# Reordering the last round of a hybrid decoder layer: F, Q, I, V, U, ZB, ZA, with the last heads among the projections

**Trace summary.** One profiled execution on the slowest core, in us unless ns is written; L12 is line 12 of the kernel. 1 busy time (PEld: TensorE's weight loads), 2 busy tenths in 40 slices (PEclk: granted clock), 3 DMA queues, 4 the chain that ended last, 5 costly groups with the idle time before them and its releaser, 6 DMA issues.

```text
span 408.0 us, 9013 instructions; the slowest of 8 cores (401.8 to 408.0 us)
## 1 busy us (share of the span) xinstructions
PE 337.6 (83%) x2800; PEld 240.8 (59%) x2824; DVE 261.8 (64%) x631; ACT 268.1 (66%) x524; POOL 210.0 (51%) x183
## 2 busy tenths in 40 slices
PE   0189978488989889988999899999999999986580
PEld 0177865156765767576747674777568748753430
DVE  0348313577856787678767865879478857847850
ACT  2449686747881889279937794587749857684222
POOL 2220070433558148823882378518974893574454
PEclk9998789798999999999999899999999999999586
DMA  7999999964451644514352424301350320130322
GB/s 196 313 247 318 277 239 275 278 214 138 133 164 63 203 145 125 194 65 118 118 168 117 116 93 135 151 0 55 103 208 2 105 104 2 51 106 2 129 78 103
DMA packets 36913, 57.61 MB, mean 141 GB/s; under 512 B 2946, under 2 KB 20226, under 8 KB 36868
## 3 DMA queue, kind: packets, MB, share of 16 engines
q1 hardware_dynamic: 36868, 57.05, 45.1%
HBM read 43.15 MB, written 13.89 MB: 140 GB/s over the span
## 4 chain that ended last, share of the span: by engine, by line
PE 44%; DVE 16%; ACT 13%; issue 13%; DMA 6%; POOL 5%; SPq 1%; POOLq 1%; DVEq 1%; ACTq 0%
PE bank L308 18%; PE bank L453 9%; PE bank L330 9%; DVE bb L781 3%; DMA sza<-w_in 2%; DVE vrs L825 2%; ACT mixT L680 2%; DVE mixT L945 1%; DMA mixT<-w_out 1%; DVE xres L955 1%; SPq L1126 1%; DVE t L929 1%; POOL rso L1076 1%; DVE stat L812 1%; ACT Tt L544 1%
## 5 line engine op out<-in xcount | busy, mean ns | idle before, releaser
L308 PE MATMUL bank<-hT,w_in_sb 128*128 128x256 bf16 x1280 | 155.7, 280 | 4.6 <-DVE hT L760 1.2
L308 PEld LDWEIGHTS bank<-hT,w_in_sb 128*128 128x128 bf16 x1280 | 126.7, 101 | 25.7 <-issue 6.2
L330 PE MATMUL bank<-w_in_sb,hT 128*128 128x512 bf16 x264 | 63.5, 386 | 8.2 <-DVE w_in_sb L742 5.2
L453 PE MATMUL bank<-w_out_sb,mixT 128*128 128x512 bf16 x256 | 60.6, 385 | 4.9 <-DVE mixT L945 1.8
L1076 POOL TENSOR_TENSOR rso<-rso,mhalf 128x4 f32<-128x4 f32 x17 | 20.8, 1225 | 64.6 <-DVE rso L909 64.6
L330 PEld LDWEIGHTS bank<-w_in_sb,hT 128*128 128x128 bf16 x272 | 26.3, 99 | 40.0 <-issue 11.4
L1091 POOL TENSOR_TENSOR xres<-xres,gf_bc 128x1024 f32<-128x1024 f32 x17 | 45.9, 2702 | 4.7 <-ACT xres L687 4.7
L453 PEld LDWEIGHTS bank<-w_out_sb,mixT 128*128 128x128 bf16 x272 | 26.3, 99 | 33.1 <-issue 5.7
L635 ACT ACTIVATE vhat<-gv,vrs 128x512 bf16<-128x512 f32 x16 | 13.0, 812 | 34.5 <-DVE vrs L825 34.5
L955 DVE TENSOR_TENSOR xres<-bank,xres 128x512 f32<-128x512 f32 x34 | 23.3, 686 | 13.7 <-PE bank L453 13.5
L1110 POOL TENSOR_TENSOR mixT<-t,gu 128x512 bf16<-128x512 bf16 x16 | 18.7, 1168 | 23.7 <-DVE t L929 23.5
(11 more groups left out here) (156 smaller groups left out, 670.0 us busy)
## 6 DMA issues: line engine op xcount, KB each, us to landing
xin<-xp SPq DMA_DIRECT2D x16, 512.0 KB, 6.8
xres<-xp SPq DMA_DIRECT2D x16, 512.0 KB, 4.7
yp<-xres SPq DMA_DIRECT2D x16, 512.0 KB, 3.1
xres<-w_in SPq DMA_DIRECT2D x20, 256.0 KB, 9.1
s0buf<-s SPq DMA_DIRECT2D x16, 256.0 KB, 3.6
ss_o<-s0buf SPq DMA_DIRECT2D x16, 256.0 KB, 3.3
mixT<-w_in SPq DMA_DIRECT2D x8, 256.0 KB, 9.9
s0buf<-w_in SPq DMA_DIRECT2D x5, 256.0 KB, 11.2
```

Source lines behind the costliest of these rows:

```text
L308: mm = e.matmul(banks[bk][:, bl * 256:(bl + 1) * 256], w_in_sb[:, c, col:col + 128], hT[r % 2][:, c, :], start=(c == 0), stop=(c == 7))
L330: mm = e.matmul(banks[bk][:], src[:, c, :], w_in_sb[:, c, 512 * g:512 * g + 512], start=(c == 0), stop=(c == 7))
L453: mm = e.matmul(banks[bk][:], mixT[yo(i) % 2][:, c, :], w_out_sb[:, c, 512 * hf:512 * hf + 512], start=(c == 0), stop=(c == 7))
```

**Timings so far.**

| What | Value |
|---|---|
| Time, median of 3 runs | 409.42 us (409.14 to 409.58) |
| Profiled execution's own time | 410.8 us |
| Its span on the slowest core (core 6) | 408.0 us |
| Spans of the 8 cores | 401.8 to 408.0 us |
| TensorE matmul busy | 337.6 us, 83% of the span |
| ScalarE busy | 268.1 us, 66% |
| VectorE busy | 261.8 us, 64% |
| GpSimd busy | 210.0 us, 51% |
| TensorE share of the chain that ended last | 44% |

**Task.**

```python
h = rms_norm(x, norm_g)
proj = einsum('bld,de->ble', h, w_in)            # 1024 -> 3584
q, f, i, z_a, u, v, z_b = split(proj)            # seven groups of 512 columns
# group A: 4 heads of 128, recurrence over the tokens
forget = lb + (1 - lb) * sigmoid(f);  k = 1 - forget
o_a, s_new = hgrn2(silu(q), log(forget), k, i, s0)   # S_t = diag(f_t) S_(t-1) + k_t v_t^T
o_a = rms_norm(o_a) * silu(z_a)
# group B: 4 heads of 128, mixing of positions inside a chunk of 128
v_n = layer_norm(gelu(v))
o_b = gelu(u) * (causal(w_s) @ v_n + b_s) * silu(z_b)
out = x + concat(o_a, o_b) @ w_out               # 1024 -> 1024
y = rms_norm(out, final_norm_g)
# also returned: the last states, and v_n of the last chunk
```

**Modification.** Only the order of calls in the last round's lists changes, on all five engines; every operation, its shape and its waits stay. TensorE's list for that round and the end:

```diff
-            scores(12), F(7, 0), F(7, 1), scores(13), o_u(12), Q(7, 0), Q(7, 1), ZA(7, 0), mix(12), o_u(13), onT(12), ZA(7, 1), ZB(7, 0), mix(13)
-            out(12, 0), ZB(7, 1), out(12, 1), U(7, 0), onT(13), U(7, 1), out(13, 0), V(14), V(15), out(13, 1), I(14), I(15), scores(14), scores(15)
-            o_u(14), mix(14), onT(14), mix(15), o_u(15), out(14, 0), out(14, 1), onT(15), out(15, 0), out(15, 1)
+            scores(12), F(7, 0), o_u(12), F(7, 1), Q(7, 0), scores(13), Q(7, 1), mix(12), onT(12), mix(13), o_u(13), I(14), out(12, 0), out(12, 1)
+            I(15), V(14), onT(13), V(15), out(13, 0), out(13, 1), U(7, 0), U(7, 1), scores(14), ZB(7, 0), o_u(14), scores(15), ZA(7, 0), mix(14)
+            ZB(7, 1), o_u(15), ZA(7, 1), onT(14), mix(15), out(14, 0), onT(15), out(14, 1), out(15, 0), out(15, 1)
```

ScalarE:

```diff
-            fsq(11), fsc(11), F(7, 0), F(7, 1), osq(12), ln(7), Q(7, 0), osq(13), Q(7, 1), ZA(7, 0), ZA(7, 1), ZB(7, 0), exps(7), ZB(7, 1), U(7, 0)
-            fsq(12), U(7, 1), fsc(12), gvv(14), gvv(15), vh(14), vh(15), fsq(13), osq(14), fsc(13), osq(15), fsq(14), fsc(14), fsq(15), fsc(15)
+            fsq(11), fsc(11), F(7, 0), F(7, 1), osq(12), Q(7, 0), Q(7, 1), ln(7), osq(13), exps(7), gvv(14), gvv(15), fsq(12), vh(14), fsc(12)
+            fsq(13), vh(15), U(7, 0), U(7, 1), osq(14), fsc(13), ZB(7, 0), ZB(7, 1), ZA(7, 0), osq(15), ZA(7, 1), fsq(14), fsc(14), fsq(15), fsc(15)
```

VectorE:

```diff
-            rf(11), sc(12), spb(12), sc(13), kks(7), rs(12), upd(12), onn(12), spb(13), t1f(12), mixA(12), scan(7), t1f(13), E(7), add(12, 0)
-            rs(13), add(12, 1), onn(13), mixA(13), upd(13), rf(12), add(13, 0), bn(14), bn(15), vr(14), add(13, 1), vr(15), I(14), vout(15), sc(14)
-            spb(14), I(15), sc(15), rf(13), upd(14), rs(14), t1f(14), onn(14), spb(15), mixA(14), upd(15), rs(15), t1f(15), add(14, 0), onn(15)
-            add(14, 1), mixA(15), rf(14), add(15, 0), add(15, 1), rf(15)
+            spb(12), sc(12), rf(11), upd(12), kks(7), rs(12), sc(13), onn(12), t1f(12), spb(13), mixA(12), scan(7), rs(13), t1f(13), E(7), onn(13)
+            I(14), upd(13), add(12, 0), add(12, 1), mixA(13), spb(14), I(15), bn(14), rf(12), bn(15), vr(14), add(13, 0), add(13, 1), vr(15), sc(14)
+            rf(13), vout(15), sc(15), rs(14), upd(14), spb(15), onn(14), t1f(14), upd(15), rs(15), mixA(14), onn(15), t1f(15), add(14, 0), mixA(15)
+            add(14, 1), rf(14), add(15, 0), add(15, 1), rf(15)
```

GpSimd, and the DMA queue of SyncE:

```diff
-            fpow(11), rpow(12), mixB(12), yg(11), rpow(13), gQ(7), mixB(13), gK(7), fpow(12), yg(12), vpow(14), vpow(15), gKh(7), rpow(14), fpow(13)
-            gP(7), mixB(14), rpow(15), yg(13), mixB(15), fpow(14), yg(14), fpow(15), yg(15)
+            fpow(11), rpow(12), yg(11), mixB(12), rpow(13), mixB(13), gK(7), gKh(7), gQ(7), vpow(14), vpow(15), fpow(12), fpow(13), yg(12), rpow(14)
+            yg(13), gP(7), mixB(14), rpow(15), mixB(15), fpow(14), yg(14), fpow(15), yg(15)
...
-            xr(12), st(11), xr(13), xr(14), vst(15), st(12), xr(15), spst(), st(13), st(14), st(15)
+            xr(12), st(11), xr(13), st(12), xr(14), xr(15), spst(), st(13), st(14), vst(15), st(15)
```

**Estimate beforehand.** TensorE bounds the kernel while projections last, then a ladder of dependent steps: some 12 us of tail are not work. Less 1.5 and 2.3 us of waiting, about 8 us come off 409.4 us: 401.3 us, range 397.5 to 406.0.

**After the run.** The kernel now needs 1.1% less time.

The changed kernel takes 405.3 us (median of 4 runs, 404.46 to 406.85) against 409.33 us before (4 runs, 409.14 to 409.58). The run of 406.85 us fell in a slower state, in which one die shows a lower granted clock than the other (the three others took 404.46 to 406.02 us), and the ratio of the fast runs is 0.9894, with a 95% interval from 0.9871 to 0.9917. So the kernel is faster by 4.0 us by the medians and by 4.3 us by the ratio. The forecast was 401.3 us with a range from 397.5 to 406.0 us, so the direction and the range held, and half of the forecast gain of 8 us did not come.

The account below looks back on a forecast made before the run.

Parts of the forecast that it names:

- What bounded the tail before: After the last projection, a ladder of dependent steps: TensorE waits 3.17, 3.06, 1.45 and 1.82 us, clock at 0.50.
- The price of the clock: In the old tail, the lower clock loses about 1.3 us on output matmuls and about 1 us on the heads' small matmuls.
- The wait ahead of tile 14's first output half: Last ZA and product ZB times U now stand just ahead of that half: an estimated 1.5 us of waiting stays.
- The new wait in the middle of the round: VectorE reads I(14) only behind scan, tile 13's normalisation and E; V(14) wants that bank: 2 to 2.5 us added.
- The strongest way to a slower end: VectorE's queue ahead of I(14) drops TensorE's clock mid-round; eight projections cost 14 us more, about 415 us; slower chance 0.05.
- So that the four waits are covered in the main: In the tail, six last-round projection groups (U, ZB, ZA), 10.5 us, behind the heads' inputs mainly cover 9.50 us of waits.
- The chain behind the last output half is the same: At the kernel's end, the chain after the last output half stays unchanged, so no term was added for it.

**Why the prediction was right in direction and half in size.**

The main cause of the measured outcome is that the heads of the last two tiles (scores, o_u and mixing of tiles 14 and 15) now run under the last projections. With the new order of projections kept and those heads put behind all projections again, the kernel took 411.58 us, slower than the 409.25 us of the kernel before on the same chip; with the overlap it takes 405.3 us. The last round, from the scores of tile 12 to TensorE's last matmul, shrank from 60.3 to 61.0 us to 55.8 us on every core.

- **What bounded the tail before: right.** The prediction named four waits of TensorE, 9.50 us together, and a granted clock of 0.50 (1.2 GHz) that they bring about. Both are what the change acts on.
- **The price of the clock: about right.** It was put at 2.3 us. On the slowest core, the last round lost 61.0 - 55.8 = 5.2 us, of which the waits account for 11.4 - 8.7 = 2.7 us, so that 2.5 us are left for matmuls that run at the higher clock. A run of the old kernel with matmuls that nobody reads in TensorE's waits had a clock of 1.00 to the last matmul. Its last round took 59.1 us, 1.2 to 1.9 us less, and it took 407.28 us, 2.3 us less than the 409.55 us of the old kernel beside it (1.4 to 2.7 us by the interval). Between a third and a half of what the change brings is therefore clock, not waiting.
- **The wait ahead of tile 14's first output half: right.** It was put at 1.5 us, for the last SiLUs and the product ZB times U; it is 1.73 us.
- **The new wait in the middle of the round: overestimated.** 2 to 2.5 us were expected where V(14) wants the bank that I(14) must leave, behind the scan. TensorE waits 0.40 us there. All waits ahead of the tail are now 0.88 + 1.12 + 0.17 + 0.40 = 2.6 us, against 0.42 + 1.26 = 1.7 us before: 0.9 us more, not 2.3. Between I(14) and V(14) TensorE has the output halves of tile 12 and I(15) to run, from 350.7 to 356.0 us, and the copy of I(14) ended at 356.3. The strongest way to a slower end, a clock that falls in the middle of the round, did not happen; it stayed at 1.00.
- **"So that the four waits are covered in the main": this step failed.** Beside the 1.73 us, TensorE waits 1.26 us for the copy of tile 15's scores and 2.90 us for the normalised output of tile 14, 4.16 us that the sum did not hold. The prediction counted six groups of projections, 10.5 us, as cover. But both groups of U stand ahead of tile 14's scores, so four, about 7.0 us, stand among the heads, against 9.50 us of waits. Nor is cover enough by itself: TensorE works through its list in order, and what it waits for comes from VectorE, which is now busy 9.79 us of 10. Part of that time is not work. The scaled state Spb of tile 15 takes 2.89 us where it takes 0.69 us alone, and a multiplication of the last v rows takes 2.70 us instead of 0.69, each while GpSimd runs a final scaling of 2.35 us. With the scaling of tile 13 moved alone, Spb took 0.69 us, the wait of 2.90 us fell to 0.70 us, and the kernel took 402.8 us. With the two v instructions moved as well, behind the last addition of tile 14, the wait of 1.26 us went too, the last round took 51.7 us and the kernel 400.31 us. So the same four groups cover the heads once VectorE is free in time. That the 1.26 us come from the held time of that multiplication (2.0 us), and not from the plain 0.7 us of each of the two, is worked out from the timeline and was not run by itself.
- **"The chain behind the last output half is the same": a small miss.** It is 11.0 us from TensorE's last matmul to the end instead of 10.3. The outputs of tiles 14 and 15 follow each other more closely now, and the last power on GpSimd, ready at 394.15 us, begins at 395.00 when the final scaling of tile 14 has left the engine.

The balance: forecast -8. The two uncovered waits add 4.2, the two waits ahead of output halves 0.4 (1.73 instead of 1.5, and 0.20), the middle takes back 1.4, the end adds 0.7, which gives -4.1; the medians differ by 4.0. Each term was measured, but that they add up so well is in part luck, since the clock's share is known only within 1 us.

The trace of the kernel before held the sign of the missed term. In it the scaled state of tile 15 takes 2.44 us beside GpSimd's product ZB times U, and TensorE's wait of 1.45 us ends just behind it. VectorE's and GpSimd's row:

```profile
382.98 2.44 DVE L872 TENSOR_TENSOR Spb<-Sst,ercol 128x512 bf16<-128x512 f32 x1
```

```profile
382.74 2.13 POOL L1096 TENSOR_TENSOR gu<-gu,szb 128x1024 bf16<-128x1024 bf16 x1
```

On the chain ahead of the wait of 3.17 us, a VectorE instruction on 128x1 elements takes 1.78 us instead of 0.16. A copy of eight columns takes 2.07 us beside a scaling, and the scan of 2.61 us stands beside a scaling of 4.33 us that takes 2.35 elsewhere. So part of what the prediction took for dependent steps was already VectorE held.

The Trainium skill, in SBUF — State Buffer, section "Who interferes with whom", says that a VectorE instruction with two SBUF inputs contends with a GpSimd instruction that reads SBUF. It also says that the shared port pair is an exclusive lock, and that the order of issue decides who blocks. By that rule, the trace agrees: both held instructions of the changed kernel have two SBUF inputs and began after GpSimd's. The normalised output of tile 14, an instruction of the same size that reads a PSUM bank (the memory that matmuls write), keeps its 0.68 us at 378.34 us beside a GpSimd product that began at 377.83.

**What to carry to other kernels.**

When work is moved under an in-order engine, ask of each thing that it will wait for not only when its producer is free, but what runs beside the producer: an instruction that takes 0.7 us alone took 2.9 us beside an uncritical GpSimd product, and moving that product was worth 2.5 us of 405.3. Instructions off the path (a final scaling, the last rows of an output) belong where every engine waits anyway; placed one step too early they cost 3 us again. And price a wait of TensorE with the clock it takes along: of the 4 us gained here a third to a half was clock.

**What the runs showed of the hardware that was not expected.**

- Waits of the same length end differently. In the run with the v rows ahead of the last mixed product, all eight cores waited 3.08 or 3.09 us; on four the next 16 matmuls took 3.61 us, on the others 5.30 to 6.56 us, the slowest at a granted clock of 0.57 in that stretch. The wait of 2.90 us in the changed kernel lowered the clock on none.
- The hold also strikes small instructions and goes both ways. With the heads behind the projections, a VectorE instruction on 128x4 elements, with one input in SBUF, took 1.38 us instead of 0.15 beside a GpSimd scaling, and ended when the scaling did. So two SBUF inputs are not needed for a hold. Before the change a scaling of 2.35 us took 4.33 us beside VectorE's scan of 2.61 us, which had begun first.
- Matmuls that nobody reads made the old kernel 2.3 us faster (407.28 against 409.55 us), by keeping the granted clock at 1.00 in TensorE's waits.
